# Two staging buffers instead of a ring of four for one expert table, and the default DMA scratch

## What was changed

The four slots of raw second-table units become two, with two load semaphores. At step j ScalarE now issues the load of unit j itself (not j+2) into slot j % 2, after the matmuls of unit j-2, and waits for it later in the same step. The first two units of the first phase are loaded ahead as before. In the last phase, where the slots of the first table are no longer used, four slots serve (two of the second table, two of the first): steps 0 and 1 issue units j and j+2, later steps issue unit j+2. The SBUF reserved for descriptors of the software DMA goes from 8192 bytes per partition to the default, 16384.

```diff
-VRING = 4
...
-        vraw = [wk(RAW + (2 + i) * UNIT, UNIT) for i in range(VRING)]
+        vraw = [wk(RAW + (2 + i) * UNIT, UNIT) for i in range(2)]
...
-        un_ld, vn_ld = [sem2(f"un_ld{i}") for i in range(2)], [sem2(f"vn_ld{i}") for i in range(VRING)]
+        un_ld, vn_ld = ([sem2(f"{n}{i}") for i in range(2)] for n in ("un_ld", "vn_ld"))
...
+        vlast, vl_ld, f_gain = vraw + uraw, [sem2(f"vl_ld{i}") for i in range(4)], sem2("f_gain")
...
-                    w4 = vraw[j % VRING].rearrange("p (d e c) -> p d e c", d=2, e=ET)
-                    wait_count(pe, "pe", vn_ld[j % VRING], c * VLOADS + (16 * (j // VRING) + 16 - VLOADS))
+                    w4 = (vraw[j % 2] if has_u else vlast[j % 4]).rearrange("p (d e c) -> p d e c", d=2, e=ET)
+                    if has_u:
+                        wait_count(pe, "pe", vn_ld[j % 2], c * (8 * NU) + (16 * (j // 2) + 16 - 8 * NU))
+                    else:
+                        pe.wait_ge(vl_ld[j % 4], 16 * (j // 4) + 16)
...
+            def last_table(j):
+
+                act.dma_start(vlast[j % 4], v_units[LAST * NU + j]).then_inc(vl_ld[j % 4], 16)
+
+            def high_v(n, r, ld, last=None):
+
+                if last is None:
+                    wait_count(act, "act", vn_ld[r], ld)
+                else:
+                    act.wait_ge(vl_ld[last % 4], 16 * (last // 4) + 16)
...
-                    wait_count(act, "act", v_mm, c * (2 * NU) + (2 * j + 2 - 2 * NU))
-                    if has_u or j + 2 < NU:
-                        second_table(c * NU + (j + 2 - NU), (j + 2) % VRING)
+                    if not (first and j < 2):
+                        wait_count(act, "act", v_mm, c * (2 * NU) + (2 * j + 2 - 2 * NU))
+                        if has_u:
+                            second_table(c * NU + (j - NU), j % 2)
+                        elif j < 2:
+                            last_table(j)
+                            act.wait_ge(lo_done, CHUNKS * NU + 2)
+                            last_table(j + 2)
+                        elif j + 2 < NU:
+                            last_table(j + 2)
...
-                    high_v(c, j)
+                    high_v(c * NU + (j - NU), j % 2, c * (8 * NU) + (16 * (j // 2) + 16 - 8 * NU), None if has_u else j)
...
-    nc = bacc.Bacc("TRN2", target_bir_lowering=False, num_devices=1, dynamic_dma_scratch_size=8192)
+    nc = bacc.Bacc("TRN2", target_bir_lowering=False, num_devices=1)
```

More of the change, by code:

```diff
@@ L2262, in build @@
         with ExitStack() as later:
-            workr = later.enter_context(nc.sbuf_tensor("workr", [P, KD * TD + 4 * D + (2 + VRING) * UNIT], F32R))
-        work = sb2("work", [P, KD * TD + 4 * D + (2 + VRING) * UNIT])
+            workr = later.enter_context(nc.sbuf_tensor("workr", [P, KD * TD + 4 * D + 4 * UNIT], F32R))
+        work = sb2("work", [P, KD * TD + 4 * D + 4 * UNIT])
         def wk(off, *dims):
@@ L2279, in build @@
         uraw = [wk(RAW + i * UNIT, UNIT) for i in range(2)]
-        vraw = [wk(RAW + (2 + i) * UNIT, UNIT) for i in range(VRING)]
-        vlo = [workr[:, RAW + i * UNIT:RAW + (i + 1) * UNIT].rearrange("p (d e c) -> p d e c", d=2, e=ET)[:, :, WHOLE:, :] for i in range(2, 2 + VRING)]
+        vraw = [wk(RAW + (2 + i) * UNIT, UNIT) for i in range(2)]
+        vlo = [workr[:, RAW + i * UNIT:RAW + (i + 1) * UNIT].rearrange("p (d e c) -> p d e c", d=2, e=ET)[:, :, WHOLE:, :] for i in (2, 3, 0, 1)]
         stage = [wk(0, NK, GTOK), wk(ROWS + D, NK, GTOK)]
@@ L2319, in build @@
         tail_row = vrow + urow
-        f_gain = sem2("f_gain")
+        vlast, vl_ld, f_gain = vraw + uraw, [sem2(f"vl_ld{i}") for i in range(4)], sem2("f_gain")
         f_eps, f_tr, f_add, f_ld, f_ready, f_sq, f_root, f_rs, f_y, f_out = (
@@ L2331, in build @@
         LAST = CHUNKS - 1
-        VLOADS = 16 * NU // VRING
         def is_first(c):
@@ L2496, in phase @@
                             vh = vhi[j % 2][q][:, e * P:(e + 1) * P]
-                            vl = vlo[j % VRING][:, q, e, :]
+                            vl = vlo[j % 2 if has_u else j % 4][:, q, e, :]
                             a_h, a_l = ahi[1 - par][:, e, :], alo[1 - par][:, e, :]
@@ L2583, in _ @@
                 act.activation(ahi[0][:, e, :], a0[:, WHOLE + e, :], ACT.Copy).then_inc(a_hi, 1)
[L2585 to L2589, removed]
+            def last_table(j):
[5 more added lines that the diff above has]
+                    act.wait_ge(vl_ld[last % 4], 16 * (last // 4) + 16)
+                raw = (vraw[r] if last is None else vlast[last % 4]).rearrange("p (d e c) -> p d e c", d=2, e=ET)[:, :, WHOLE:, :]
                 for d in range(2):
@@ L2729, in low_a, with low_v @@
                 v.tensor_tensor(alo[par][:, e - WHOLE, :], hbuf[:, e % 2, :], ahi[par][:, e - WHOLE, :].bitcast(F32), ALU.subtract).then_inc(a_done, 1)
-            def low_v(n, r, slot):
-                raw = vraw[slot].rearrange("p (d e c) -> p d e c", d=2, e=ET)[:, :, WHOLE:, :]
+            def low_v(n, r, last=None):
+                slot = r if last is None else last % 4
+                raw = vlast[slot].rearrange("p (d e c) -> p d e c", d=2, e=ET)[:, :, WHOLE:, :]
                 for d in range(2):
@@ L2800, in phase @@
                                            op1=ALU.add, accum_out=hid[:, j:j + 1]).then_inc(u_used, 1)
-                    low_v(c * NU + (j - NU), j % 2, j % VRING)
+                    low_v(c * NU + (j - NU), j % 2, None if has_u else j)
                     if j == 0 and not first:
```

## The computation

```python
def block(args):                      # peer(), per token: 8 heads x 16 chosen experts
    xb, ib, gb = args
    hid = jnp.einsum('pd,phkd->phk', xb, u[ib])
    act = jax.nn.gelu(hid) * gb
    return jnp.einsum('phk,phkd->pd', act, v[ib])

x = x + peer(rms_norm(x, W['norm_ffn_g'][l]), W['peer_w_q'][l], W['peer_sub_keys'][l],
             W['peer_u'][l], W['peer_v'][l])
y = rms_norm(x, norm_final_g)
```

## The kernel as it stood

| what | value |
|---|---|
| median of 3 runs | 4800.2 us (4800.11 to 4800.23) |
| profiled execution | 4800.23 us, span 4798.7 us |
| busy over the span | PE 95%, VectorE 71%, ScalarE 27%, GpSimd 28% |
| loads of second-table units | 256, 512.0 KB each, median 8.1 us to landing |
| loads of first-table units in the phases | 240, 512.0 KB each, median 8.0 us to landing |
| stretch 3500 to 4000 us | PE busy 500.0 us, VectorE 459.8 us, ScalarE 130.9 us; DMA share 0.98, 377 GB/s; granted clock 1.00 |
| stretch 3000 to 3500 us | PE busy 487.8 us, VectorE 444.0 us; DMA share 0.97, 366 GB/s; granted clock 0.99 |
| ScalarE in 3500 to 4000 us | waits 346.7 us for PE before making a high part of the first table (56 times, longest 6.8 us) |

### Profiler output for the unedited kernel

The page is one execution under the profiler, slowest core; times in us unless marked ns, Lnnn a source line. Parts: engine busy times, 40 slices in busy tenths (PEclk is TensorE's granted clock), DMA queues, the critical chain, the costliest instruction groups (busy, mean ns, idle before and its releaser), DMA issues. The chain is left out here.

```text
span 4798.7 us, 84568 instructions
## 1 busy us (share of the span) xinstructions
PE 4555.8 (95%) x28205; PEld 4362.4 (91%) x28205; DVE 3410.1 (71%) x4571; ACT 1318.1 (27%) x2054; POOL 1324.8 (28%) x936
## 2 busy tenths in 40 slices
PE   8999989999999999999688999999999999999995
PEld 8999989999998998999678999999999999999994
DVE  4889882334433331068896898888899999999998
ACT  4232323222221221142372222222222222222222
POOL 0111132121212333323002333333333333333333
PEclk8999999999999999999899999999999999999998
DMA  3222323221224433232268999999999999999998
GB/s 119 83 87 87 88 66 98 72 69 60 73 76 154 136 113 144 72 121 70 75 201 330 366 362 365 368 361 367 368 370 381 378 378 375 376 376 374 381 377 332
DMA packets 283687, 1085.62 MB, mean 226 GB/s; under 512 B 23696, under 2 KB 104464, under 8 KB 209936
## 3 DMA queue, kind: packets, MB, share of 16 engines
q0 software_dynamic: 74752, 538.99, 28.6%
q1 hardware_dynamic: 168336, 400.91, 25.3%
q10 hardware_dynamic: 40320, 142.10, 7.6%
HBM read 1017.03 MB, written 64.88 MB: 225 GB/s over the span
## 5 line engine op out<-in xcount | busy, mean ns | idle before, releaser
L489 PE MATMUL ps<-xhi,hi 128*128 128x320 f32 x2560 | 775.4, 316 | 32.2 <-POOL lo L1391 15.6
L489 PE MATMUL ps<-xlo,hi 128*128 128x320 f32 x2560 | 763.7, 311 | 0.0
L2460 PE MATMUL ps<-xhi,whi 128*128 128x384 f32 x2048 | 693.9, 339 | 18.0 <-issue 18.0
L2499 PE MATMUL ps<-ahi,vhi 128*128 128x384 f32 x1536 | 667.5, 435 | 33.8 <-DVE workr L2737 33.8
L2460 PE MATMUL ps<-xlo,whi 128*128 128x384 f32 x2048 | 689.9, 337 | 0.0
L2573 ACT ACTIVATE whi<-work 128x1024 fp32r<-128x1024 f32 x240 | 254.6, 1061 | 1522.3 <-PE ps L2465 1437.3
L2799 DVE CUSTOM_DVE_ANT_0 work<-work,keep 128x2048 f32<-128x2048 f32 x256 | 585.0, 2285 | 35.3 <-DMA work<-in_peer_u,cur_u 23.9
L2764 DVE SCALAR_TENSOR_TENSOR keep<-work,act_w,keep 128x2048 f32<-128x2048 f32 x256 | 600.2, 2345 | 1.9 <-DVE keep L2826 0.9
L2863 POOL DMA_INDIRECT work<-in_peer_v,cur_v x256 | 371.4, 1451 | 754.7 <-DVE keep L2764 729.4
L489 PEld LDWEIGHTS ps<-xhi,hi 128*128 128x128 f32 x2560 | 486.5, 190 | 37.3 <-POOL lo L1391 16.2
L2500 PE MATMUL ps<-alo,vhi 128*128 128x384 f32 x1536 | 520.1, 339 | 0.0
(11 more groups left out here) (336 smaller groups left out, 8186.9 us busy)
## 6 DMA issues: line engine op xcount, KB each, us to landing
work<-in_v_units ACTq DMA_DIRECT2D x256, 512.0 KB, 8.1
work<-in_u_units SPq DMA_DIRECT2D x240, 512.0 KB, 8.0
keep<-in_w_first SPq DMA_DIRECT2D x160, 512.0 KB, 3.6
keep<-in_w_units SPq DMA_DIRECT2D x32, 1024.0 KB, 4.9
gates_dram<-work SPq DMA_DIRECT2D x8, 3072.0 KB, 11.8
gbuf<-gates_dram SPq DMA_DIRECT2D x31, 768.0 KB, 9.6
arena<-in_w_units SPq DMA_DIRECT2D x32, 512.0 KB, 4.0
gates_T<-keep SPq DMA_DIRECT2D x32, 320.0 KB, 2.2
```

Source lines behind the costliest of these rows:

```text
L489: m = pe.matmul(out[:, o:o + HT], w[:, k, :], x[:, 8 * kh + k, c], start=kh == 0 and i == 0, stop=kh == 1 and i == 23)
L2460: pe.matmul(out, h3[:, k, :], (xlo if m % 2 else xhi)[:, 8 * half + k, :], start=half == 0 and m == 0, stop=False)
L2499: pe.matmul(out, vh, a_h, start=False, stop=False)
```

## On the chip

New time over old: 1.0070, so slower.

The changed kernel takes 4827.4 us (median of 18 runs, 4804.3 to 4850.1) against 4795.4 us for the kernel before in the same comparison: a ratio of 1.0070, 95% interval 1.0055 to 1.0086. It is slower by about 32 us; 4905 us, with a range from 4830 to 5010 us, had been forecast.

What follows compares the result with a forecast made beforehand. PE's 8.64 us step was taken to bound the kernel before, and a serial load chain of about 9.03 us after. 4800 us plus 100 for 240 longer steps and 4 for the last phase gave about 4905 us, range 4830 to 5010.

Steps and rivals of the forecast that it cites:

- PE sets the step: In the phases PE has no gap and sets a step of 8.64 us, two issues of second-table loads apart.
- loads become serial: ScalarE's second-table loads run one at a time, each issued only after the one before has landed.
- the gap between a landing and the next issue: On ScalarE, 1.27 us per serial step: two high parts 0.93, activation high part 0.19 on average, semaphores 0.15.
- the way to no change: Landing falls below 7.35 us, the serial chain fits PE's 8.64 us, only the last phase loses: 4804 us; within 0.2%, chance 0.12.
- a step of 9.03 us: Phase step after the change, about 0.42 us more than before, +100 us over 240 steps.
- a mean of 8.6 us before: Mean phase step of the kernel before, from which the added 0.42 us per step was counted.
- landing time of 7.75 us: Second-table loads land in about 7.75 us after the change, since a longer step thins the traffic.
- a wait for low parts in each of 240 steps: In the phases PE waits for VectorE's low parts in every step.
- For the last phase 4 us: The last phase starts its first two loads late: +4 us.
- For the scratch nothing: The larger scratch may let GpSimd issue gathers a little earlier, off the path: 0 us.

## Review

### Why the forecast had the direction right and the size wrong

**The main cause.** The kernel became 32 us slower because the change takes away the step of lead that a second-table load had: ScalarE now issues unit j's load and waits for it in the same step, so its high part comes later, VectorE has less slack for the low part behind it, and PE at times has to wait: PE stood idle for 37.9 us of the phases instead of 22.9 us. With the four slots, the old scratch and the old last phase kept, and only the loads issued at their own step, the kernel took 1.0069 of the time before (1.0045 to 1.0092), against 1.0070 for the whole change. With one step of lead instead of two it took 0.9999 (0.9977 to 1.0021). With the scratch alone put back the changed kernel stayed at 1.0074 (1.0047 to 1.0102).

**What held: PE sets the step, and loads become serial.** The prediction took PE's 8.64 us step as the bound and said that loads would run one at a time. After the change 157 of the 220 loads on whose landing ScalarE waited (2620 us to the last first-table high part) were followed by the next issue within 0.6 us of the start of the high part, at a median of about 0.33 us.

**What failed: the gap between a landing and the next issue.** The prediction built the serial step as landing + 1.27 us: 0.93 us for the two high parts, 0.19 us for the high part of an activation, 0.15 us for semaphores. Measured, the gap is 0.33 us: ScalarE's next DMA goes out while the high parts still run. In the timeline the high part starts at 3753.83, the next issue is at 3754.17 and the second high part starts at 3754.26. Over the 220 loads the mean from issue to high part is 8.06 us, and 8.06 + 0.33 = 8.39 us is under PE's 8.64, so the chain does not bind all along. It does bind for a while: the 157 loads that were followed at once took 8.55 us on average, a serial step of 8.88 us. The other 63 took 6.83 us, and the next issue came 1.74 us after the high part on average, since ScalarE's waits for other engines stand between the two, so there the chain had time to spare. What the forecast had named as the way to no change, a chain that fits into PE's step, came true in part, through the short gap and not through a short landing. Late in a chunk the steps are 8.62 us before and after. The Trainium skill has the reason in Perfetto Trace Analysis: by its Sequencer Loop and its section on a DVE / Act engine instruction, the sequencer pushes such an instruction into a wait queue and goes on, while in the section on the HWDGE DMA instruction the semaphore wait, and the time in which the descriptors are generated, are the sequencer's own. This case's trace agrees: the issue at 3754.17 precedes the high part at 3754.26 that stands ahead of it in the program.

**The failed step was tested.** With one wait added to the changed kernel, so that the next load is issued only when both high parts are done (a median gap of 1.18 us), it took 4905.2 us, ratio 1.0242 (1.0196 to 1.0288), with a mean step of 9.09 us. So the size of this gap decides between a loss of 0.7% and one of 2.4%. The relief in landing is there too: the time from issue to high part fell from 8.06 to 7.45 us as the step grew from 8.81 to 9.09 us.

**Where that agreement is luck.** The forecast had been 4905 us and a step of 9.03 us. It counted this step from a mean of 8.6 us before; the trace before has 8.73 us over these steps, since the first steps of a chunk are longer. From 8.73 us the same step adds 0.30 us, or 72 us in all and not 100. Its landing time of 7.75 us did not come with the change either (the median to landing, over the program, is 8.3 us, against 8.1 us before), only with the added wait (7.5 us). And even with that wait PE did not wait for a low part in every step: it did so 56 times, 50.8 us in all. The rest came in another way. PE was idle 69.7 us of the phases there (22.9 us before) and busy 40.5 us longer with the same matmuls, part of it at the lower clock: the granted clock was 0.50 for 61.4 us of the phases, against 20.5 us before and 23.9 us after the change.

**What failed with it: PE does not wait in every step.** Forecast was a wait for low parts in each of 240 steps. The waits show 15, 26.9 us in all (2.5 us before), and the mean step grew by 0.08 us, not 0.42. Most of that growth, 16.9 of 19.3 us, sits in the first four steps of a chunk. There VectorE also has a gate and the coefficients, and at times a gap that the profile gives to "issue". PE has 8 gaps over 1 us before, 22.7 us in all, and 13 after, 33.9 us; 7 of the 8 and 11 of the 13 stand about 140 us or a multiple of it apart, which is two chunks, the body of the loop. One such place after the change, VectorE and then PE:

```profile
4009.64 1.03 DVE L2752 TENSOR_TENSOR workr<-work,vhi 128x384 fp32r<-128x384 f32 x2 [1.35 <-ACT vhi L2598]
...
4017.16 1.23 DVE L2731 TENSOR_TENSOR wlo<-work,whi 128x1024 fp32r<-128x1024 f32 x1 [2.89 <-issue]
...
4021.53 1.02 DVE L2752 TENSOR_TENSOR workr<-work,vhi 128x384 fp32r<-128x384 f32 x2
```

```profile
4019.85 0.81 PE L2492 MATMUL ps<-aT,work 128*128 128x384 f32 x2
4022.38 0.41 PE L2500 MATMUL ps<-ahi,vhi 128*128 128x384 f32 x1 [1.72 <-DVE workr L2752]
```

VectorE has lost 1.35 us to a late high part, then has a gap of 2.89 us, and its low part of unit 0, begun at 4021.53, lets PE wait 1.72 us. The longest such wait also shows what a gap costs beyond itself:

```profile
2745.39 0.66 PE L2500 MATMUL ps<-ahi,vhi 128*128 128x384 f32 x1 [5.64 <-DVE workr L2752]
2745.84 0.52 PE L2501 MATMUL ps<-alo,vhi 128*128 128x384 f32 x1
```

PE was idle for 5.64 us, and the granted clock was 0.50 (1.2 GHz) from 2741.7 to 2748.5 us; a matmul of L2501 takes 0.52 us there and 0.33 us at 4022.63. PE was busy for 3.12 of these 6.8 us, so the lower clock cost some 1.6 us more, as an estimate. It does not follow every gap: 5 of the 13 over 1 us. On average the low part of unit 0 begins 8.4 us after that step's first-table high part, against 6.8 us before, and that of unit 1 begins at 7.7 us against 5.1. The runs fit a lateness that is carried from load to load, though none shows it directly: with only unit 0's load late, and a step of lead for all others, the kernel took 0.9999 (0.9984 to 1.0013), and the low parts of units 0 and 1 began at 7.0 and 6.2 us. With units 0 and 1 given their lead back and units 2 to 7 late, it took 1.0021 (1.0002 to 1.0039), so most of the loss goes but perhaps not all.

**The smaller terms.** For the last phase 4 us were forecast; the stretch from the last first-table high part to the end is 5.9 us longer in the profiled execution. That was not isolated, and the same stretch varies from 121.8 to 126.0 us among the runs that kept the old last phase and from 125.5 to 127.7 us among those with the new one. For the scratch nothing was forecast, and nothing was found.

**What stays open.** How the loss divides between the serial issue (a long landing makes the next load late too) and the later high part in itself; a run with the loads issued by another queue, which would part the two, was not tried. What the gap called "issue" on VectorE and PE at some chunk starts consists of was not tried either; it is there before the change too (18.0 us on PE in the phases, 6.9 us after). How much of PE's longer busy time the lower clock explains was not separated.

### What to carry to other kernels

Count a load's lead in steps of the engine that bounds the loop, and set it against the landing time at the traffic that the loop itself makes: here a landing near 8 us against a step of 8.64 us needed one step of lead, and a second one bought nothing, nor did two more slots without a lead. As issued here, one step of lead needs a third slot, since units j-1, j and j+1 are held at once; the Trainium skill says in DMA: Bandwidth & Descriptors, Rules for kernel authors, to issue a DMA early and wait on its semaphore late, and the run with one step of lead (0.9999) agrees. Before you call a chain through an engine serial, look in the timeline at what its next DMA issue waits for: here it waited for the wait ahead of it, not for the arithmetic behind that wait, and this was 0.33 us instead of 1.27 us a step. A slack that averages out inside a loop body is lost first where the body has its extra work, so look for the gaps of the engine that bounds the loop and where in the body they stand, and take the mean step of before over the whole body: 8.73 us here, not the 8.6 us of its quiet part. When a later test lands on a forecast number, compare each term before you call the model right.

### What the runs showed of the hardware that I had not expected

- A DMA issue of ScalarE overtakes ScalarE arithmetic that stands ahead of it in the program: 0.33 us after the start of the first of two high parts that take 0.94 us together.
- The landing time of the same 512 KB went with the loop's traffic: 8.06 us from issue to high part at 371 to 373 GB/s, 7.45 us at 352 to 353 GB/s. The gap grew by 0.85 us (medians 0.33 and 1.18), the step by 0.28 us only; the 0.61 us by which loads came sooner is a part of the difference, the slack that the chain had is another.
- A gap of a few us on TensorE can cost more than itself: around a gap of 5.64 us the granted clock was 0.50 for 6.8 us.
- Twice the DMA scratch changed neither the time (1.0074 with the small one, 1.0070 with the large one) nor clearly GpSimd's issue of a gather (1352 and 1339 ns).
